# Writing out the expert loop of TensorE in the pass that always runs

## The chip, the cores and the metric

The program runs on one core of a Trainium2 chip, in one launch. The metric is the device time of that launch in microseconds (us). Below, TensorE is called PE, VectorE DVE, ScalarE ACT, and SyncE, which here issues every load and store, SP. A "quad" is the unit in which the expert stage works: four blocks of 128 hidden columns of one expert.

## The reference

The reference is a two-layer encoder trunk on one sequence of 256 tokens with a model width of 1024, all in float32. Layer 0 mixes the tokens with a bidirectional RWKV-7 recurrence and an attention over grouped heads, and ends with a dense SwiGLU network. Layer 1 mixes them with a gated linear attention and ends with eight experts, of which each token uses the two that its router scores highest. The change touches only these experts:

```python
def moe_swiglu(h, router, w_gate, w_up, w_down):
    logits = (hf @ router).astype(jnp.float32)
    top_val, top_idx = lax.top_k(logits, TOP_K)          # 2 of 8 experts for each token
    gates = jax.nn.softmax(top_val, axis=-1)
    ...
    def expert_block(inp):
        x_blk, e = inp
        return (jax.nn.silu(x_blk @ w_gate[e]) * (x_blk @ w_up[e])) @ w_down[e]
    ...
    y = jnp.zeros((T, D), h.dtype).at[row_tok].add((yb * row_gate[:, None]).astype(h.dtype))
```

Each expert has a gate, an up and a down matrix of 1024 x 3584, so all eight together are 8 x 3 x 1024 x 3584 numbers of 4 bytes, about 352 MB that have to be read.

## The kernel before

The kernel is written engine by engine: each engine has its own instruction list, and semaphores with explicit waits order them. The order of the work on each engine is the order of the Python code.

In the expert stage (PE's part from line 1891 on), an expert gets room for 96 tokens in one pass. The first pass, `Pass(0)`, always runs. If some expert was given more than 96 tokens, a second or third pass would follow; these stand behind an `If` on each engine (`all_passes`, line 1836). In the run shown they are jumped over.

Within a pass, an expert's 28 blocks of 128 hidden columns are taken four at a time: seven quads (`QUADS`) for each expert, 56 in all. One quad on PE is one call of `step`:

- three `phase` calls multiply the 96 gathered tokens with the gate and up columns of four blocks. The array is used in four strips of 32 columns, so that a weight load is 128 x 32 and three strips take one block while the fourth takes a share of another (line 1959, 64 products each; a float32 product shows as two in the trace's counts beside the program's list);
- `down` multiplies the previous quad's hidden rows with the down matrix (line 1986, 48 in the trace);
- `turn` transposes this quad's hidden rows (line 1968, 3);
- in the first quad of each expert after the first, `scatter` adds the expert before to the tokens' sums (line 1997, 8).

While PE does the next phases, ACT applies SiLU to the gate columns (line 2061), DVE multiplies by the up columns (line 2142) and copies the turned rows back (line 2146).

SP streams the weights. Each quad needs four "fronts" (gate and up columns of a block, 1024 KB, line 1776) and four "backs" (down rows, 512 KB, line 1780). There are two sets of buffers, for even and odd quads. SP reloads a front as soon as the phase that used it has signalled `phase_done`, and the backs as soon as `down` has signalled `down_e_done`: it runs two quads ahead of PE.

PE, ACT and DVE each have an engine loop (`Fori`) of three rounds, each of which covers 14 quads, that is two experts; the last two experts stand behind the loop, written out. SP has a loop of its own with a short body of two quads. The loops of the engines are not tied together other than by the semaphores. On PE the body begins with the second quad of an even expert and ends with the first quad of the next even expert (`step(i + 1, 0, 1)`, line 2037). Inside the loop, quad numbers are register values, so the waits of PE compare a semaphore with a register that has been computed from `i`. PE's loop is at line 2032.

The dense network of layer 0 also has a PE loop (line 1188): five rounds of four pairs with their down products, 288 matmuls in a round.

Of the kernel before, what the change touches and what calls it, by code (L numbers as in the profile page):

```python
# [19 lines left out]
E = 8  # L20
# [67 lines left out]
def program(nc, io):  # L88
# [13 lines left out]
    with ctx:  # L102
# [1788 lines left out]
        def moe_products(pe, at):  # L1891
            p, quads0, e0 = at.p, at.quads0, at.e0
# [55 lines left out]
            def phase(x, slots, parity, uses):  # L1948

                tile = BLOCK_TILE[x]  # L1950
                loaded, before = front_sem(parity, tile)
                each = 32 if tile == 1 else 16
                pe.wait_ge(loaded, uses * each + (before + each * (ALL_QUADS // 2 * p + 1)))
                out = ps[4 + x // 2][:, (x % 2) * S:(x % 2 + 1) * S]
                own, shared = front_home(parity, tile), front_home(parity, SHARED_TILE)
                for k in range(KT):
                    for strip in range(STRIPS + 1):
                        group, w = (strip, own) if strip < STRIPS else (x, shared)
                        last = nc.tensor.matmul(out[STRIP * strip:STRIP * (strip + 1)], slots[:, k, STRIP * group:STRIP * (group + 1)],  # L1959
                                                w[:, k * S:(k + 1) * S], start=(k == 0), stop=(k == KT - 1), skip_group_check=True,  # L1960
                                                tile_position=(0, STRIP * strip))
                last.then_inc(phase_done, 1)

            def turn(quad):

                pe.wait_ge(hidden_e_ready, quad + (quads0 + 1))
                for x in range(3):
                    last = nc.tensor.transpose(ps[4][:, x * P:(x + 1) * P], hidden_e[:, x], ident)  # L1968
                last.then_inc(turned_e, 1)
# [6 lines left out]
            def down(quad, parity, uses, first=False):  # L1976

                pe.wait_ge(back_loaded[2 * parity + 1], uses * 64 + 64 * (ALL_QUADS // 2 * p + 1))
                pe.wait_ge(turned_ready, quad + (quads0 + 1))
                for r in range(6):  # L1980
                    for strip in range(STRIPS + 1):
                        half, group, t = DOWN_STRIPS[strip][r]
                        begins = first and all(half != before[0] for before in DOWN_STRIPS[strip][:r])
                        rows = turned[:, t, STRIP * group:STRIP * (group + 1)] if t < 3 else turned[:, group, CAP:P]
                        w = back_home(parity, BLOCK_TILE[t] if t < 3 else SHARED_TILE)
                        last = nc.tensor.matmul(ps[half][STRIP * strip:STRIP * (strip + 1), :], rows, w[:, half * 512:(half + 1) * 512],  # L1986
                                                start=begins, stop=False, skip_group_check=True, tile_position=(0, STRIP * strip))
                last.then_inc(down_e_done, 1)

            def scatter(e, end=False):  # L1990

                pe.wait_ge(acc_zero, 4 + 4 * (p + 1))
                for half in range(2):
                    pe.wait_ge(y_split_ready, e * 2 + (2 * e0 + half + 1))
                    for t in range(TT):
                        for n in range(2):
                            last = nc.tensor.matmul(ps[SUM_BANK[2 * half + t]][:, :], (back_now_y if half else back_now)[:, t * P:(t + 1) * P],  # L1997
                                                    y_split[n][:, half * 512:(half + 1) * 512], start=False, stop=False,
                                                    skip_group_check=True)
                if end:  # L2000
                    last.then_inc(scattered, 1)

            def step(i, b, q, scattering=True):

                quad, here = i * (2 * QUADS) + (QUADS * b + q), QUADS * b + q
                slots = slots_of[b if q < QUADS else 1 - b]
                if q == QUADS:
                    pe.wait_ge(slots_ready, i * 2 + (e0 + b + 2))
                for n, x in enumerate(IN_TIME):
                    if n == 1:  # L2010
                        pe.wait_ge(turned_ready, quad + quads0)
                    phase(x, slots, here % 2, i * QUADS + here // 2)
                    if n == 0 and q == 1 and scattering:
                        scatter(i * 2 + (b - 1))
                down(quad - 1, (here - 1) % 2, i * QUADS + (here - 1) // 2, first=(q == 1))
                turn(quad)
# [12 lines left out]
            weigh_slots()  # L2029
            turn(0)  # L2030
            step(0, 0, 1, scattering=False)
            with pe.Fori(0, E // 2 - 1) as i:
                for q in range(2, QUADS + 1):
                    step(i, 0, q)
                for q in range(1, QUADS + 1):
                    step(i, 1, q)
                step(i + 1, 0, 1)
            last_pair = E // 2 - 1
            for q in range(2, QUADS + 1):
                step(last_pair, 0, q)  # L2040
            for q in range(1, QUADS):
# [146 lines left out]
        with nc.Block(no_gpsimd_drain=True) as block:  # L2188
# [5 lines left out]
            @block.tensor  # L2194
            def _(pe):
                project_out(pe, G_OUT1, T_OUT1, 4)
                def turn_res(n):
                    pe.wait_ge(out_added, 8 + 2 * (n // 2) + 2)
                    for k in range(4 * (n // 2), 4 * (n // 2) + 4):
                        last = nc.tensor.transpose(ps[n][:, (k % 4) * P:(k % 4 + 1) * P], xT[:, k, (n % 2) * P:(n % 2 + 1) * P], ident)  # L2200
                    last.then_inc(res_turned, 1)

                pe.wait_ge(router_ready, 1)
                for k in range(KT):
                    if k % 2 == 0:
                        pe.wait_ge(out_added, 8 + k // 2 + 1)
                    last = nc.tensor.matmul(ps[4][0:E, 0:S], router_gain[:, k * E:(k + 1) * E], xT[:, k], start=(k == 0), stop=(k == KT - 1))  # L2207
                last.then_inc(logits_t_ready, 1)
                for n in range(4):
                    turn_res(n)  # L2210
                pe.wait_ge(logits_t_copied, 1)
                for t in range(TT):
                    last = nc.tensor.transpose(ps[6][:, t * E:(t + 1) * E], logits_t[0:E, t * P:(t + 1) * P], ident[0:E, 0:E])
                last.then_inc(logits_ready, 1)
                keep_running(pe, 5, 7)
                pe.wait_ge(chosen_ready, 1)
                nc.tensor.matmul(ps[5][:, 0:E], cst("before"), chosen[:, 0], start=True, stop=True)
                nc.tensor.matmul(ps[5][:, E:2 * E], cst("ones"), chosen[:, 0], start=True, stop=False)
                nc.tensor.matmul(ps[5][:, E:2 * E], cst("before"), chosen[:, 1], start=False, stop=True)
                nc.tensor.matmul(ps[5][:, 2 * E:3 * E], cst("ones"), chosen[:, 0], start=True, stop=False)  # L2220
                nc.tensor.matmul(ps[5][:, 2 * E:3 * E], cst("ones"), chosen[:, 1], start=False, stop=True).then_inc(ranks1_ready, 1)
                keep_running(pe, 4, 7)
                all_passes(pe, moe_products)
# [195 lines left out]
```

## Time and profile before

| | us |
|---|---|
| median of three runs | 1585.83 (1585.44 to 1586.0) |
| the profiled execution's own time | 1581.32 |
| its span, first to last instruction | 1579.5 |
| PE busy | 1508.0 (95% of the span) |
| DVE busy | 462.9 (29%) |
| ACT busy | 364.6 (23%) |

The expert stage takes the last 940 us of the span, from about 640 us on. A view called "chain of waits" follows the work back from the last instruction: from each instruction to what released it, or to the one before it on the same engine. In it "issue" is time in which an engine waited for nothing that the profile shows. "Waits" lists who stood idle for whom. "Windows" gives busy times within stretches that one chooses, with the granted clock of PE as a share of full speed (PEclk) and the share of time in which the DMA engines were busy. A busy PE means that matmuls were in its pipeline; it says nothing on how fast they came.

### The profile page before, as it was taken

The page shows a single profiled execution, that of the slowest core. Times are in us where ns is not written, and L with a number is a line of the kernel's source. Part 1 is how long each engine was busy: PE and PEld are TensorE (multiplying, and loading weights), DVE is VectorE, ACT ScalarE, POOL GpSimd, SP SyncE. Part 2 cuts the span into 40 slices and gives each one's busy share as a digit, 9 for nine tenths or more (in the row PEclk, how much of TensorE's full clock was granted, in tenths as well). Part 3 has the DMA queues.
Part 4 walks back from the last instruction along what each step waited for, and adds up shares of the span by engine and source line. Part 5 has one row for each costly group of instructions (what it writes and reads, how often), then busy time and mean ns, then how long its engine had stood idle before and what let it go on. Part 6 is the DMA issues. An engine that isn't in the chain of part 4 may idle for free.

```text
span 1579.5 us, 44589 instructions
## 1 busy us (share of the span) xinstructions
PE 1508.0 (95%) x20400; PEld 1004.9 (64%) x20400; DVE 462.9 (29%) x729; ACT 364.6 (23%) x606; POOL 0.2 (0%) x4
## 2 busy tenths in 40 slices
PE   6998988999999889999999899999899999999997
PEld 6877878999989877545454445445445445454553
DVE  6876357655565863100100000100000100100101
ACT  4764245444354454000000000000000000000000
POOL 0000000000000000000000000000000000000000
PEclk9999999999999999999999999999999999999999
DMA  8003014545544106999999899999899999999992
GB/s 339 24 1 123 3 55 149 200 166 193 177 155 163 73 17 267 337 390 388 370 393 392 318 372 395 373 384 396 321 372 393 377 391 391 372 387 390 370 360 83
DMA packets 72446, 427.30 MB, mean 271 GB/s; under 512 B 8208, under 2 KB 8208, under 8 KB 38096
## 3 DMA queue, kind: packets, MB, share of 16 engines
q1 hardware_dynamic: 72272, 424.58, 70.3%
q8 instruction: 158, 2.59, 0.7%
q14 instruction: 16, 0.13, 0.0%
HBM read 423.50 MB, written 1.05 MB: 269 GB/s over the span
## 4 chain that ended last, share of the span: by engine, by line
PE 62%; issue 1%; DVE 0%; ACT 0%; DVEq 0%
PE bank L1959 38%; PE bank L1986 18%; PE bank L1968 2%; PE bank L1997 1%; PE bank L1919 1%; PE bank L156 1%; PE bank L157 0%; PE bank L158 0%; PE bank L1908 0%; PE bank L2207 0%; PE bank L1944 0%; ACT xn L2231 0%; DVE x_tok_low L2114 0%; ACT scratch L2233 0%; DVE xn L2186 0%
## 5 line engine op out<-in xcount | busy, mean ns | idle before, releaser
L1959 PE MATMUL bank<-ring,scratch 128*32 128x256 f32 x4224 | 302.5, 384 | 10.0 <-issue 10.0
L1986 PE MATMUL bank<-scratch 128*32 128x512 f32 x2688 | 299.5, 592 | 0.7 <-DVE scratch L2146 0.7
L1959 PE MATMUL bank<-ring,small 128*32 128x256 f32 x3840 | 296.7, 380 | 0.0
L1959 PEld LDWEIGHTS bank<-ring,scratch 128*32 128x32 f32 x4224 | 167.5, 111 | 94.0 <-issue 20.0
L2061 ACT ACTIVATE small<-bank 128x384 f32<-128x384 f32 x56 | 27.5, 491 | 840.9 <-PE bank L1959 840.9
L1959 PEld LDWEIGHTS bank<-ring,small 128*32 128x32 f32 x3840 | 161.2, 110 | 72.0 <-issue 6.1
L2142 DVE TENSOR_TENSOR small<-small,bank 128x384 f32<-128x384 f32 x56 | 31.1, 555 | 600.0 <-ACT small L2061 600.0
L1986 PEld LDWEIGHTS bank<-scratch 128*32 128x32 f32 x2688 | 88.6, 110 | 177.1 <-issue 167.7
L153 DVE TENSOR_TENSOR w_low<-ring,w_high 128x1024 fp32r<-128x1024 f32 x129 | 150.5, 1221 | 32.1 <-ACT w_high L150 32.0
L150 ACT ACTIVATE w_high<-ring 128x1024 fp32r<-128x1024 f32 x129 | 126.8, 1046 | 47.2 <-PE bank L158 37.4
L156 PE MATMUL bank<-x_high,w_high 128*128 128x256 f32 x416 | 122.8, 295 | 11.4 <-DVE x_low L153 7.2
L157 PE MATMUL bank<-x_low,w_high 128*128 128x256 f32 x416 | 119.0, 286 | 0.0
L158 PE MATMUL bank<-x_high,w_low 128*128 128x256 f32 x416 | 118.8, 286 | 0.0
L1959 PE MATMUL bank<-scratch,small 128*32 128x256 f32 x1536 | 113.3, 379 | 0.0
L2146 DVE COPY scratch<-bank 128x384 f32<-128x384 f32 x56 | 31.2, 558 | 248.8 <-PE bank L1968 248.8
L156 PE MATMUL bank<-x_gain_high,w_high 128*128 128x256 f32 x352 | 100.1, 284 | 0.6 <-DVE x_gain_low L309 0.6
L157 PE MATMUL bank<-x_gain_low,w_high 128*128 128x256 f32 x352 | 99.6, 283 | 0.0
L158 PE MATMUL bank<-x_gain_high,w_low 128*128 128x256 f32 x352 | 99.6, 283 | 0.0
L156 PEld LDWEIGHTS bank<-x_high,w_high 128*128 128x128 f32 x416 | 81.0, 195 | 16.8 <-issue 9.8
L1959 PEld LDWEIGHTS bank<-scratch,small 128*32 128x32 f32 x1536 | 63.1, 110 | 43.9
L1959 PE MATMUL bank<-scratch 128*32 128x256 f32 x1152 | 85.1, 379 | 0.0
L157 PEld LDWEIGHTS bank<-x_low,w_high 128*128 128x128 f32 x416 | 81.2, 195 | 0.8 <-issue 0.7
(353 smaller groups left out, 1759.0 us busy)
## 6 DMA issues: line engine op xcount, KB each, us to landing
ring<-in_w_moe SPq DMA_DIRECT2D x168, 1024.0 KB, 8.1
scratch<-in_w_moe SPq DMA_DIRECT2D x224, 512.0 KB, 6.5
scratch<-in_w_moe SPq DMA_DIRECT2D x56, 1024.0 KB, 8.6
ring<-in_w_ffn SPq DMA_DIRECT2D x22, 1536.0 KB, 6.2
ring<-in_w_in SPq DMA_DIRECT2D x15, 1536.0 KB, 7.5
ring<-in_w_out SPq DMA_DIRECT2D x6, 1536.0 KB, 6.5
scratch<-in_x SPq DMA_DIRECT2D x2, 512.0 KB, 3.9
out_y<-xn SPq DMA_DIRECT2D x4, 256.0 KB, 2.8
```

Source lines behind the costliest of these rows:

```text
L150: return nc.scalar.activation(dst, src, ACT.Copy)
L153: return nc.vector.tensor_tensor(dst, src, high.bitcast(f32), sub)
L156: nc.tensor.matmul(out, left[0], right[0], start=start, stop=False, **flags)
L157: nc.tensor.matmul(out, left[0], right[1], start=False, stop=False, **flags)
L158: return nc.tensor.matmul(out, left[1], right[0], start=False, stop=stop, **flags)
L1919: last = nc.tensor.matmul(ps[GATHER_BANK[k % 4]][:, 0:HALF * CAP].rearrange("p (e c) -> p e c", e=HALF), x_tok_split[n][:, t, k * P:(k + 1 ...
L1959: last = nc.tensor.matmul(out[STRIP * strip:STRIP * (strip + 1)], slots[:, k, STRIP * group:STRIP * (group + 1)], w[:, k * S:(k + 1) * S], ...
L1968: last = nc.tensor.transpose(ps[4][:, x * P:(x + 1) * P], hidden_e[:, x], ident)
L1986: last = nc.tensor.matmul(ps[half][STRIP * strip:STRIP * (strip + 1), :], rows, w[:, half * 512:(half + 1) * 512], start=begins, stop=Fals ...
L2061: nc.scalar.activation(hidden_e, two_banks[:, :, 0:P], ACT.Silu).then_inc(silu_e_ready, 1)
L2142: nc.vector.tensor_tensor(hidden_e, hidden_e, two_banks[:, :, P:2 * P], mul).then_inc(hidden_e_ready, 1)
L2146: nc.vector.tensor_copy(turned.rearrange("p a b -> p (a b)"), ps[4][:, 0:3 * P]).then_inc(turned_ready, 1)
```

## The change

Only the code of PE's pass changes. The loop's body is given a name, `pair_of_experts(i)`. In pass 0 it is called from Python three times with the numbers 0, 1 and 2, so that PE's instruction list holds the body three times in a row, with no loop around it and with numbers in place of registers. In the passes behind the `If`, PE keeps the loop. ACT, DVE and SP keep their loops in every pass.

```diff
             turn(0)
             step(0, 0, 1, scattering=False)
-            with pe.Fori(0, E // 2 - 1) as i:
+            def pair_of_experts(i):
+
                 for q in range(2, QUADS + 1):
                     step(i, 0, q)
                 for q in range(1, QUADS + 1):
                     step(i, 1, q)
                 step(i + 1, 0, 1)
+
             last_pair = E // 2 - 1
+            if p == 0:
+                for pair in range(last_pair):
+                    pair_of_experts(pair)
+            else:
+                with pe.Fori(0, last_pair) as i:
+                    pair_of_experts(i)
             for q in range(2, QUADS + 1):
                 step(last_pair, 0, q)
```

PE's list at the end of the loop's body before: `down` (L1986) and `turn` (L1968) of the body's last quad, then the loop's count and its branch (L2032), and behind the branch the first quad after the loop. `bank` is the accumulator memory, `ring` and `scratch` hold weights and gathered tokens.

```order
L1986 MATMUL bank<-scratch 32x512 x24
L1966 REGISTER_ALU
L1968 MATMUL bank<-const,small 128x128 x3
L2032 REGISTER_ALU
L2032 COMPARE_AND_BRANCH
L1959 MATMUL bank<-ring,scratch 32x256 x96
L1986 MATMUL bank<-scratch 32x512 x24
```

The same place on PE now, at the end of the first copy of the body; the second copy follows.

```order
L1986 MATMUL bank<-scratch 32x512 x24
L1968 MATMUL bank<-const,small 128x128 x3
L1959 MATMUL bank<-ring,scratch 32x256 x96
L1986 MATMUL bank<-scratch 32x512 x24
L1968 MATMUL bank<-const,small 128x128 x3
```

The branch and the two register operations are gone, and the matmuls stand in the same order. In the loop the branch was taken twice, back to the body's first instruction, and fell through at the end of the third round. The other place is the body's beginning on PE. Before, an unconditional branch leads into the loop, and register operations and register waits (shown as ISA) stand between the matmuls of the first quad:

```order
L1968 MATMUL bank<-const,small 128x128 x3
L2032 UNCONDITIONAL_BRANCH
L2032 ISA
L1959 MATMUL bank<-ring,scratch 32x256 x32
L2011 ISA
L1953 ISA
L1959 MATMUL bank<-ring,scratch 32x256 x32
L1953 REGISTER_ALU
L1959 MATMUL bank<-ring,scratch 32x256 x32
L1978 ISA
L1986 MATMUL bank<-scratch 32x512 x24
```

PE at the same place now:

```order
L1968 MATMUL bank<-const,small 128x128 x3
L1959 MATMUL bank<-ring,scratch 32x256 x96
L1986 MATMUL bank<-scratch 32x512 x24
L1968 MATMUL bank<-const,small 128x128 x3
L1959 MATMUL bank<-ring,scratch 32x256 x32
```

The waits are carried by the matmuls themselves now, against constants; the matmuls did not move against each other.

## Rows read from the trace of the kernel before

**Rows 1.** The page: its first line, and the instruction queue (packets, MB, share).

```profile
span 1579.5 us, 44589 instructions
...
q8 instruction: 158, 2.59, 0.7%
```

**Rows 2.** Waits of PE, 640 to 1580 us: total us, times, longest.

```profile
PE bank L1959 <- issue: 10.0, 4, 3.7
```

**Rows 3.** Chain of waits near 890 us: start, us, what.

```profile
890.74 3.71 issue
894.45 4.10 PE bank L1959 x42
898.55 1.57 issue
...
914.14 1.86 PE bank L1959 x31
```

**Rows 4.** Chain of waits near 1128 us.

```profile
1128.11 3.67 issue
...
1135.96 1.09 issue
...
1151.09 0.98 PE bank L1959 x13
```

**Rows 5.** The whole chain, at the loop's entry and at its exit.

```profile
660.16 0.48 PE bank L1968 x3
660.64 10.50 PE bank L1959 x192
...
676.77 10.50 PE bank L1959 x192
...
1364.58 0.48 PE bank L1968 x3
1365.06 10.50 PE bank L1959 x192
...
1381.18 10.50 PE bank L1959 x192
```

**Rows 6.** Windows: rounds 1 to 3, behind the loop, after a pause, dense network.

```profile
660.64:890.74 230.10, 230.10 (x3419) 114.67 (x3418) 18.26 (x32) 12.09 (x24) 0.00 (x0) 1.00 0.99 384
890.74:1128.11 237.37, 232.09 (x3418) 116.60 (x3418) 18.25 (x32) 12.09 (x24) 0.00 (x0) 0.99 0.97 373
1128.11:1365.06 236.95, 232.19 (x3423) 116.65 (x3426) 18.25 (x32) 12.10 (x24) 0.00 (x0) 0.99 0.97 374
1365.00:1560.25 195.25, 195.25 (x2923) 97.15 (x2923) 14.67 (x26) 9.11 (x19) 0.00 (x0) 1.00 0.91 349
898.55:914.14 15.59, 14.03 (x205) 8.05 (x208) 0.56 (x1) 0.49 (x1) 0.00 (x0) 0.98 0.71 247
277.40:443.00 165.60, 165.60 (x1383) 165.60 (x1382) 97.19 (x116) 70.38 (x96) 0.00 (x0) 1.00 0.52 185
```

**Rows 7.** Waits of SP's queue in the loop, 660.64 to 1365 us.

```profile
SPq L1776 <- PE bank L1959: 341.0, 126, 8.3
SPq L1780 <- PE bank L1986: 165.2, 42, 4.1
```

**Rows 8.** Fronts, issue to landing, 660.64-776, 776-890.74, 1440-1530 us.

```profile
DMA to landing us min/median/max: 6.3/8.1/10.1
...
DMA to landing us min/median/max: 6.6/8.7/10.2
...
DMA to landing us min/median/max: 6.8/8.4/10.4
```

**Rows 9.** SP's issues in order of time: the shared front near 886 us.

```profile
885.84 0.33 SPq L1776 DMA_DIRECT2D scratch<-in_w_moe  x1
```

**Rows 10.** Waits behind a sequencer: SP at the end; PE in the whole span.

```profile
SPq L2188 <- PEq L2188: 0.3, 1, 0.3
...
PE bank L156 <- PEq L1612: 1.9, 1, 1.9
```

## The prediction

> **What bounds the kernel now.** I began with PE's waits in the expert stage, 640 to 1580 us [rows 2]. Apart from two short ones behind the last quad there is one row: PE stood idle 10.0 us in four pieces, and what ended them is "issue", which means that nothing in the profile was waited for, no semaphore and no transfer. So over the whole stage PE sets the pace, and four holes are all it loses.
>
> Then the chain of waits, to see where the holes are [rows 3, 4]. They come in two pairs, at 890.74 (3.71 and 1.57 us) and at 1128.11 (3.67 and 1.09 us). The reader is to see that these are the starts of the second and the third round of PE's loop: the branch at the body's end, taken backwards, is what lies before each. At the loop's entry (660.64) and where the branch falls through at its end (1365.06) the same chain has no hole: `turn` ends and the first phase begins at once [rows 5].
>
> Last, the windows of the three rounds [rows 6]. Each round is the same 14 quads. The first takes 230.10 us with PE busy in all of them; the second takes 237.37, the third 236.95. The 12 quads written out behind the loop show again no idle PE, at the pace of the first round.
>
> **The change part by part.**
>
> *The two backward branches go.* The undisturbed time of one quad is 676.77 - 660.64 = 16.13 us in the loop and 1381.18 - 1365.06 = 16.12 behind it [rows 5]. The quad behind the first backward branch lasts from 890.74 to 914.14, that is 23.40 us [rows 3], so 7.28 over. The quad behind the second lasts from 1128.11 to 1151.09, 22.98 us [rows 4], so 6.86 over. Sum 14.14 us. The rounds say the same: 237.37 - 230.10 = 7.27 and 236.95 - 230.10 = 6.85, sum 14.12 [rows 6]. This is more than the 10.0 us of "issue", because between the two holes PE is called busy while it is fed slowly: 42 products take 4.10 us [rows 3], where 192 take 10.50 [rows 5], so 42 should take 2.30. The first quad's account is then 3.71 + 1.57 + 1.80 = 7.08 of 7.28, and the rest is spread over the next products.
>
> I read this as code loading: instructions are brought by a queue of their own, 158 packets and 2.59 MB [rows 1], and after a jump back to a body of 3418 matmuls and as many weight loads [rows 6] its beginning has to be brought again, at first more slowly than PE uses it up. The neighbouring case is the dense network's loop, with 288 matmuls in a round: 165.60 us of it, 1383 matmuls or nearly five rounds, have PE busy throughout [rows 6]. So a backward branch by itself costs next to nothing, and the long body is what makes it dear.
>
> By the Trainium skill ("Runtime: NRT & Kernel Launch", Instruction fetch mechanics) PE holds some 2048 instructions, loads follow in straight order, and a taken branch to code that is no longer held stalls until it is fetched; the body of some 6800 would not be held and the dense one of 576 would, which both rows bear out, and the sum stays 14.1.
>
> *Two more copies of the body come.* Their price is whether straight code keeps up with PE. The nearest rows are the same quads in straight order: round 1, which is run through for the first time, and the 12 quads behind the loop [rows 6], both without a hole and with the DMA engines as busy as ever. I take 0. The other end would be that all of what is saved returns, 14.1; it is the second rival.
>
> *Register operations and register waits go.* In the loop they stand between matmuls, and yet a quad takes 16.13 us inside and 16.12 where they are absent [rows 5]. They lie beside PE's running matmuls: 0, and at most 14 x 3 x 0.01 = 0.4 us.
>
> *What is late next.* PE comes to quads 16 and 30 some 7 us earlier against the loads. A load is issued when PE sets its buffer free, so SP moves with PE: in the loop it waited 341.0 and 165.2 us for PE and for nothing else [rows 7]. The tightest front is the shared one: freed last in a quad and needed first two quads later. In the quad before the first pause it was issued at 885.84 [rows 9]; without the pause its use begins at 890.74 + 16.12 = 906.86, so it has 21.0 us, and the longest landing is 10.4 [rows 8]. 10.6 us are spare, so 0. DVE and ACT finish their round a quad before PE does, so their own branches do not fall on PE's holes; PE's waits name neither of them inside the loop [rows 2]. 0.
>
> *The end.* PE still jumps over the two later passes; these moved in its list, so where they lie in what is being loaded changes. At the end SP waited 0.3 us for PE's sequencer [rows 10], so a slower or faster jump can show. I have no row for this jump itself; the nearest is a block change of PE, 1.9 us [rows 10]. I take 0 and keep -1.9 to +1.9.
>
> **The sum** against the profiled execution: span 1579.5 - 14.1 = 1565.4 [rows 1], and with the 1.8 us that lie around it (1581.32 - 1579.5) 1567.2. The median of the runs shown is 1585.83, 4.5 above the profiled execution. I keep that offset: 1585.83 - 14.1 = 1571.7 us. Bounds: a gain of only the idle 10.0 us gives 1575.8; all of the 14.1 and 1.9 more at the end gives 1569.8.
>
> **The rivals.**
>
> *The loads become the bound (slower).* For it: the DMA engines are busy 0.99 of round 1, and in the stretch after a pause only 0.71 [rows 6], so the pauses are where the loads catch up, and they go. If loading a quad took longer than PE's 16.12 us, landings would grow from quad to quad. They do a little: the median is 8.1 us in the first half of round 1 and 8.7 in the second [rows 8], 0.6 in some 7 quads, 0.09 a quad. Over the 54 quads that now follow without a pause this makes 4.6 us, under the 10.6 spare. PE would wait from 0.2 us a quad on (10.6 / 54). To end slower than before by more than 0.2% (3.2 us), 10.6 + 14.1 + 3.2 = 28 us would have to pile up, 0.52 us a quad, six times what is seen; then the time is 1589 or more. Against it: after the last pause the 12 quads to the end show a median of 8.4, no higher than in round 1 [rows 8], and SP's waits end with PE alone.
>
> *The pause is not the branch's (no change).* The holes would belong to bringing in this stretch of code, and the straight list would have them at some other place, or the dense loop's free branch [rows 6] says that a branch costs nothing and something unseen in quads 16 and 30 does. Then the time stays 1585.8. Against it: the same quads are run at the entry and behind the exit without a hole [rows 5], and the holes stand only where the branch was taken.
>
> By the Trainium skill ("Advanced Engine Details and Errata", Control Flow Timing) a compare-and-branch takes about 108 ns, so two would be worth 0.2 us, and the time by that 1585.6. The dense loop agrees with that figure and the two quads' 7.28 and 6.86 us do not, which is why I give this little.
>
> *Half of it.* Code loading keeps pace with PE only just, and one or two smaller holes come with the straight list: 4 to 7 us gained, 1579 to 1582.
>
> **How the numbers follow.** The forecast, 1571.7, has a chance of 0.88; half of it 0.05; no change 0.05; the loads 0.02. From the bounds of the first the range is 1569.4 to 1576.0: the gain's two ends, 0.4 us of spread of the runs shown below, and nothing of the rivals, which together hold 0.12. What a measurement here can tell from no change is about 0.2%, 3.2 us. Faster by more than that: the first two cases, 0.93. Within it: 0.05. Slower: 0.02.
>
> **What would show it.** Right: PE has no "issue" left in the expert stage; three times 14 quads take 230.1 us each; the chain passes from `turn` into the next phase at both old branch places as it did at 660.64; the DMA share stays at 0.99 through all 54 quads; landings stay under 11 us. Step wrong: a hole of some us anywhere in the 42 quads (straight code doesn't keep up); PE waiting for a transfer, with landings growing from copy to copy (the loads); PE's sequencer named at the end with more than 2 us (the jump). The forecast as a whole falls if the median is above 1576.

## The result and the profile after

| | before, us | after, us | ratio, 95% interval |
|---|---|---|---|
| first comparison, median | 1585.72 (1585.44 to 1586.0, 4 runs) | 1566.04 (1562.9 to 1566.69, 4 runs) | 0.9882 [0.9868, 0.9895] |
| second comparison | 1586.28 (13 runs) | 1567.22 (4 runs) | 0.989 [0.9859, 0.9921] |
| third comparison | 1583.25 (9 runs) | 1567.86 (5 runs) | 0.9904 [0.9888, 0.9919] |
| profiled execution of the first | 1581.32, span 1579.5 | 1566.1, span 1564.3 | |

The kernel became faster, by 19.7 us in the first comparison, 19.1 in the second and 15.4 in the third. Forecast were 14.1 us and 1571.7, with a range from 1569.4 to 1576.0, and the measured time lies below that range. In the profiled executions alone the difference is 15.2.

The page of after begins so; the last of these lines is the instruction queue's (packets, MB, share), as in [rows 1]:

```profile
span 1564.3 us, 44453 instructions
...
PE 1502.3 (96%) x20400; PEld 1000.0 (64%) x20400; DVE 462.8 (30%) x729; ACT 364.6 (23%) x606; POOL 0.2 (0%) x4
...
q8 instruction: 154, 2.52, 0.6%
```

PE executes the same 20400 matmuls. Its waits from 640 us to the end, the view of [rows 2], now hold only the two short ones behind the last quad; the row of "issue" is gone:

```profile
PE bank L1997 <- DVE y_low L2145: 1.7, 1, 1.7
PE bank L1986 <- DVE scratch L2154: 0.7, 1, 0.7
```

The chain of waits at the two places of [rows 3, 4] (start, us, what), around 889 and 1119 us:

```profile
888.92 0.48 PE bank L1968 x3
889.40 10.50 PE bank L1959 x192
899.90 5.15 PE bank L1986 x48
905.05 0.48 PE bank L1968 x3
...
1119.02 0.48 PE bank L1968 x3
1119.50 10.50 PE bank L1959 x192
1129.99 5.15 PE bank L1986 x48
```

`turn` (L1968) ends and the next phase (L1959) begins at once, and the quad lasts 905.53 - 889.40 = 16.13 us. The windows of the three rounds, which answer to the first three of [rows 6] (the last three figures of a line are the granted clock of PE, the DMA share and GB/s):

```profile
659.28:889.40 230.12, 230.12 (x3423) 114.73 (x3426) 18.26 (x32) 12.10 (x24) 0.00 (x0) 1.00 1.00 383
889.40:1119.49 230.09, 230.09 (x3423) 114.73 (x3426) 18.25 (x32) 12.09 (x24) 0.00 (x0) 1.00 0.99 386
1119.49:1349.59 230.10, 230.10 (x3423) 114.75 (x3426) 18.25 (x32) 12.09 (x24) 0.00 (x0) 1.00 1.00 385
```

All three take what the first round took before. Over the three rounds, then, the two profiles differ by the 14.1 us of the forecast; the rest of their 15.2 lies outside: the first round begins 1.4 us earlier (659.28 in place of 660.64), and what follows the third is 0.3 us longer. So the question left by the result is not in these two profiles: where do the other 4.5 us of the medians come from?

The loads did not become the bound. Fronts from issue to landing, in the first 117 us of the loop, in its last 109, and in the 75 us near the end, as in [rows 8]:

```profile
DMA to landing us min/median/max: 6.9/8.2/10.4
...
DMA to landing us min/median/max: 6.8/8.7/9.9
...
DMA to landing us min/median/max: 5.9/8.3/10.0
```

There is no growth over the 54 quads, although the DMA engines are busy 0.99 to 1.00 of the three rounds.

### The profile page after: what moved, and what is told of

Same layout as the page of the kernel before. It is cut to its first block, busy times and chain, and to the rows that moved or that the text cites. A ratio compares the mean times of both kernels' runs of the same rounds, so it can differ in the third digit from the quotient of the medians.

```text
span 1564.3 us, 44453 instructions
## 1 busy us (share of the span) xinstructions
PE 1502.3 (96%) x20400; PEld 1000.0 (64%) x20400; DVE 462.8 (30%) x729; ACT 364.6 (23%) x606; POOL 0.2 (0%) x4
## 4 chain that ended last, share of the span: by engine, by line
PE 62%; DVE 0%; ACT 0%; issue 0%; DVEq 0%
PE bank L1959 38%; PE bank L1986 18%; PE bank L1968 2%; PE bank L1997 1%; PE bank L1919 1%; PE bank L156 1%; PE bank L157 0%; PE bank L158 0%; PE bank L1908 0%; PE bank L2215 0%; PE bank L1944 0%; ACT xn L2239 0%; DVE x_tok_low L2122 0%; ACT scratch L2241 0%; DVE xn L2194 0%
## 5 line engine op out<-in xcount | busy, mean ns | idle before, releaser
L1986 PE MATMUL bank<-scratch 128*32 128x512 f32 x2688 | 298.7, 592 | 0.7 <-DVE scratch L2154 0.7
L1959 PE MATMUL bank<-ring,scratch 128*32 128x256 f32 x4224 | 298.6, 382 | 0.0
L1959 PE MATMUL bank<-ring,small 128*32 128x256 f32 x3840 | 296.7, 380 | 0.0
L1959 PEld LDWEIGHTS bank<-ring,scratch 128*32 128x32 f32 x4224 | 164.4, 110 | 83.0 <-issue 6.2
L1959 PEld LDWEIGHTS bank<-ring,small 128*32 128x32 f32 x3840 | 161.2, 110 | 72.0 <-issue 6.1
L1986 PEld LDWEIGHTS bank<-scratch 128*32 128x32 f32 x2688 | 87.6, 110 | 177.7 <-issue 168.2
L1959 PE MATMUL bank<-scratch,small 128*32 128x256 f32 x1536 | 113.3, 379 | 0.0
L1959 PEld LDWEIGHTS bank<-scratch,small 128*32 128x32 f32 x1536 | 63.1, 110 | 43.9
L1959 PE MATMUL bank<-scratch 128*32 128x256 f32 x1152 | 85.1, 379 | 0.0
```

## The experiments

In all of them a "pause" is what the first quad behind a taken branch lasts longer than 16.12 us. The "entry" is the start of the second quad of the first expert, where PE's loop began before.

**The two kernels again, for more profiles.** No edit.

> The kernel before, once more, for a second profile. The gain was 19.7 us by the medians and 14.1 in the two profiles from the first expert quad on, so some 4.5 us of the median of before lie outside what its one profiled execution (1581.3) shows. Theory 1, the branches: a typical execution pays more for each backward branch than that one did; time 1585.7, rounds 2 and 3 of PE's loop near 239.5 each (9.4 over round 1), first expert quad behind the loop's entry at 660 to 661 us as before. Theory 2, the front: rounds 2 and 3 stay at 237 (7 over), and the loop is entered some 4.5 us later, near 665 us. Theory 3, the end: loop and front as profiled, and the stretch behind the last matmul 4.5 us longer than 9 us.

> The kernel after, once more. Theory 1 (branches): 1566, all rounds 230.1, loop entry 659 to 661 us. Theory 2 (front): 1566 with the entry at 659, that is the written-out list for some reason has the shorter front in most executions; a run near 1562 would have its 4 us in the front too. Theory 3 (end): 1566, end stretch 9 us.

> The kernel before, a third profile. If its pauses differ from one execution to the next (7.3 and 6.9 in the first profile, 10.3 and 7.6 in the second), these lie between 6.9 and 10.5 each and the sum between 14 and 20; the loop's entry between 659 and 664 us. If the second profile was the odd one: 14.1 again.

> The kernel before, a fourth profile. So far every profiled time is the loop's entry (659 to 663 us) plus the pauses (14.0, 14.2 and 17.9 us in three profiles of before) plus 906 to 907 us. If the missing 4.5 us of the forecast are pauses, the pauses of this and the next two looks spread from 14 to 20 and average over 15.5 while the entry averages the same as in after (659.3 and 661.6). If they are the front, the pauses stay at 14 and the entry averages 663 or more.

> A fifth profile of before; as for the fourth: pauses of 14 to 20 with the entry at 659 to 663 (pauses vary), or pauses of 14 with an entry of 663 or more (front).

> A sixth profile of before; as for the fourth: pauses of 14 to 20 with the entry at 659 to 663 (pauses vary), or pauses of 14 with an entry of 663 or more (front).

> The kernel after against before on this chip, in five rounds: if a typical execution pays 16 to 19 us for the two backward branches, before less after is 16 to 19 here too, with no pause in this profile; if the two pauses of the first profile (14.1) are typical and the rest was the front's chance, 14 to 15.

Each line of the table is one profiled execution; entry and pauses are read from its chain of waits, and the rest is its time less these two.

| execution | time | entry | pauses | rest |
|---|---|---|---|---|
| before, first | 1581.32 | 660.6 | 7.3 + 6.9 | 906.5 |
| b_again | 1586.95 | 662.6 | 10.3 + 7.6 | 906.5 |
| b_look2 | 1582.32 | 661.3 | 7.1 + 6.8 | 907.1 |
| b_look3 | 1589.43 | 663.2 | 10.4 + 9.5 | 906.3 |
| b_look4 | 1583.53 | 659.2 | 10.1 + 8.0 | 906.2 |
| b_look5 | 1582.57 | 660.9 | 8.0 + 7.3 | 906.4 |
| after, first | 1566.1 | 659.3 | none | 906.8 |
| a_again | 1568.75 | 661.6 | none | 907.1 |
| a_look2 | 1568.34 | 661.4 | none | 907.0 |

The rest is the same within 0.9 us for both kernels, so entry and pauses are all that varies. The entry spreads over 4 us in before (mean 661.3) and over 2.4 in after (mean 660.8): the part ahead of the experts, which the change does not touch, differs from one execution to the next. The two pauses of a profile spread from 14.0 to 19.9 us in sum, mean 16.5, and the first profile had nearly the shortest. The end has no part in it; that theory falls. The theory of a front that is longer by 4.5 us falls too, since the entry of before averages only 0.5 us later. What is left is pauses of 14 to 20 us, and a chance of some 2 us in the entry either way. The last expectation missed: the third comparison gives 15.4 us, between its two cases. Over all timed runs of the two kernels before has a mean of 1584.8 us (55 runs) and after one of 1566.9 (13 runs), 18.0 apart.

How a long pause looks is best seen in the chain of b_look3 behind its first branch, against [rows 3]:

```profile
892.81 0.48 PE bank L1968 x3
893.28 3.40 issue
896.69 2.77 PE bank L1959 x42
899.46 3.57 issue
903.03 10.91 PE bank L1959 x147
```

The same two holes, behind `turn` and behind 42 products. The first hole is no longer than it was, the second is 3.57 in place of 1.57, and the 147 products behind it take 10.91, where the pace of [rows 5] (192 in 10.50) makes 8.04.

The windows over these products show what makes them slow. First the 42 and the 147 products of the first profile, then those of b_look3:

```profile
894.45:898.55 4.10, 4.10 (x42) 1.88 (x43) 0.00 (x0) 0.00 (x0) 0.00 (x0) 0.66 0.94 372
900.11:908.30 8.19, 8.19 (x151) 5.97 (x154) 0.00 (x0) 0.00 (x0) 0.00 (x0) 1.00 0.63 205
...
896.69:899.46 2.77, 2.77 (x42) 1.47 (x43) 0.00 (x0) 0.00 (x0) 0.00 (x0) 1.00 1.01 346
903.03:913.94 10.91, 10.91 (x151) 6.80 (x154) 0.00 (x0) 0.00 (x0) 0.00 (x0) 0.75 0.46 147
```

It is PE's clock: behind a hole the granted clock falls from 1.00 to 0.50 (from 2.4 to 1.2 GHz) for some us. In b_look2 it is 0.50 over all of the 5.32 us of the 42 products. At 1.00 the 42 products take 2.77 us and the 147 take 8.19; 10.91 x 0.75 is 8.18. So a pause has two parts: the holes, and products at the lower clock behind them. An estimate, time x (1 - granted clock) summed over the products of the quads behind the two branches, gives the clock 2.8 to 6.2 us of a profile's pauses; the holes make 8.4 to 12.4, and some 1.2 remain.

When the clock falls matters too. In the first profile it falls while the 42 products run, and the second hole is then shorter. In b_look3 it is still down behind the second hole, and the 147 products pay for it. In six of the twelve first quads behind a branch the 147 products run at full clock, and these pauses are 6.8 to 7.6 us; in the other six, part of them run at the lower level, and the pauses are 8.0 to 10.4. The 147 products so differ by up to 2.7 us, while the second hole, where there is one, ends 8.6 to 9.9 us after the branch: the clock makes the larger part of the spread.

**One backward branch in place of two.** The first body is written out, the loop covers the other two.

```diff
             if p == 0:
-                for pair in range(last_pair):
-                    pair_of_experts(pair)
+                pair_of_experts(0)
+                with pe.Fori(1, last_pair) as i:
+                    pair_of_experts(i)
             else:
```

> First body written out, then PE's loop over the other two: one backward branch in place of two. Theory 1 (a typical branch costs 9.8): 1575.9. Theory 2 (front or placement, branch 7.1): 1566 + 7.1 = 1573.1 if the front goes with code that is written out at all, 1585.7 - 7.1 = 1578.6 if it goes with a loop being there. One pause only in the chain, at the start of the third round.

Measured 1573.21 us (ratio to before 0.9928 [0.9899, 0.9957]), 6.0 over after's 1567.22 on the same chip. The chain near 1121 us shows the only pause:

```profile
1121.29 3.41 issue
1124.70 5.35 PE bank L1959 x64
1130.05 0.25 issue
1130.30 7.11 PE bank L1959 x128
...
1143.04 3.14 PE bank L1959 x53
```

The quad lasts 1143.04 - 1121.29 = 21.75 us, a pause of 5.63. The time came out where the second theory had it, but neither theory foresaw why: this branch is cheaper than any of the twelve in the six profiles of before. What differs is where the body lies in PE's list, and the second hole comes behind 64 products and is nearly gone; the granted clock is 0.68 over the 64 products and 1.00 behind the second hole. That raised the next two theories, placement and competition.

**The body moved by 108 and by 60 instructions.** Before, with the loop as it was; the dummy matmuls with which PE bridges the router's work ahead of the experts become more and smaller ones.

```diff
-                keep_running(pe, 5, 7)
+                keep_running_narrow(pe, 20, 7)
...
-                keep_running(pe, 4, 7)
+                keep_running_narrow(pe, 16, 7)
```

`keep_running_narrow` issues the same kind of matmul with 32 x 64 in place of 128 x 256. The kernel with 60 has the first of the two edits only.

> Before, with PE's nine dummy matmuls ahead of the expert stage (256 columns each) replaced by 36 shorter and narrower ones, 108 instructions more and about the same time; the loop's beginning so lies 108 instructions further on. Two backward branches as before. Theory P (placement): the pause depends on where in a block of code the branch lands; the second hole of before, some 42 products after the first, is the landing block's end, and 108 instructions further on that end is out of reach, so each pause is like the one of one_branch, 5.6 to 6.6, and the time 1578 to 1580. Theory Q (competition): the pause depends on how long code loads wait among weight loads, wherever the branch lands: 7 to 10 each, 1583 to 1587.

> As the kernel with 108 more instructions, but 60 more: only the first five dummies are replaced. Theory P: the landing block ends some 14 products after the branch in place of 42, the second hole comes at once and nothing is hidden behind the first products: 9 to 11 each, 1586 to 1589. Theory Q: no different from before, 7 to 10 each, 1583 to 1587.

Before takes 1583.08 us on this chip (19 runs). Moved by 108, the kernel takes 1576.37 us (0.9955 [0.994, 0.997] of before), less than the 1578 to 1580 of the theory of placement; moved by 60, 1588.52 (1.0034 [1.0013, 1.0055]), inside its 1586 to 1589. In the chains behind the first branch, first with 60:

```profile
892.35 3.37 issue
895.72 1.06 PE bank L1964 x12
896.77 4.41 issue
901.18 11.42 PE bank L1964 x178
```

and with 108:

```profile
889.32 3.69 issue
893.01 10.57 PE bank L1964 x192
903.58 5.15 PE bank L1991 x48
```

(L1964 and L1991 are the lines 1959 and 1986 here.) A product is a weight load and a matmul, so 60 instructions are 30 products: the second hole moved from behind 42 products to behind 12, just 30 earlier. With 108 more it would have moved past the branch's target, and it is gone. The pauses are 10.0 and 11.3 us with 60, and 3.8 and 5.2 with 108, where 9 to 11 and 5.6 to 6.6 had been expected. So code is brought in blocks, and the second hole stands where the block in which the branch lands ends: the next block is not there yet. The theory of placement holds, with a price for the good place that is lower than it gave; the theory that the place plays no part falls.

The Trainium skill ("Advanced Engine Details and Errata", ISA Cache) has lines of 16 KB, 256 instructions; 131 packets for 2.15 MB in the kernel with short loops below are 16.4 KB each and agree.

The two pauses with 108 also show the clock's part by itself. Their only holes are alike, 3.69 and 3.63 us, and the 192 products behind them are not:

```profile
893.01:903.58 10.57, 10.57 (x196) 6.64 (x200) 0.00 (x0) 0.00 (x0) 0.00 (x0) 1.00 0.90 318
...
1126.81:1138.91 12.10, 12.10 (x196) 6.65 (x200) 0.00 (x0) 0.00 (x0) 0.00 (x0) 0.87 0.77 269
```

Behind the first the clock stays up, behind the second it falls, and the 1.5 us between the two pauses are these products. Why it fell once and not the other time, no run shows.

**Half the weight traffic.** Before, with half the bytes in each load from the second use of a buffer on. The other half of each matrix is left out, so the result is not the reference's, and only the time is of use.

```diff
-                    load_back(sp, parity, tile, i * 8 + (4 * parity + tile))
+                    load_back(sp, parity, tile, i * 8 + (4 * parity + tile), D if first else D // 2)
...
-                        load_front(sp, parity, tile, i * 8 + (8 + 4 * parity + tile))
+                        load_front(sp, parity, tile, i * 8 + (8 + 4 * parity + tile), D)
```

> Before, where the loads of the expert weights after the first two quads bring only the first half of each front and back (the rest of a buffer keeps older weights); PE's work is the same. Theory Q: with half the traffic a code load waits less: each pause 4 to 5 us, time near 1576. Theory P: 7 to 10 each as before, two holes at the same products, 1581 to 1587.

Measured 1573.07 us in one run, and in its chain:

```profile
889.63 1.65 issue
891.28 2.77 PE bank L1959 x42
894.06 0.83 issue
894.88 8.19 PE bank L1959 x147
```

The holes stand at the same products as in [rows 3], for the body lies where it lay, and are 1.65 and 0.83 us in place of 3.71 and 1.57; the pauses are 3.2 and 3.5 us, less than the theory of competition gave and about half of the shortest before. The window of its first round has the DMA engines busy 0.62 of the time:

```profile
660.00:890.00 230.00, 229.63 (x3414) 114.35 (x3406) 18.13 (x33) 12.07 (x24) 0.00 (x0) 1.00 0.62 194
```

So both theories hold a part: the place of the body decides how many blocks PE has to stand still for, and the weight loads lengthen each of these stops. The second hole ends 5.3 and 5.6 us after the branch here, in place of 8.6 to 9.9. Part of the gain is the clock's: the 42 and the 147 products take 2.77 and 8.19 us, as at full clock, behind both branches. That the holes of before differ from one execution to the next because of what else stands in the DMA engines is likely by this, but not shown.

**Short loops.** After, with quads 2 to 5 of each of the six experts as a loop of two rounds of two quads.

```diff
+                def four_quads(b):
+
+                    with pe.Fori(0, 2) as j:
+                        for first in (2, 3):
...
+                short = p == 0
+                if short:
+                    four_quads(0)
-                for q in range(2, QUADS + 1):
+                for q in range(6 if short else 2, QUADS + 1):
                     step(i, 0, q)
```

(and the same for the other expert of the pair.)

> Written out as after, but in each of the six experts of the three bodies quads 2 to 5 run as a PE loop of two rounds of two quads: six backward branches, each to a body of 486 matmuls. If a long body that is no longer held makes the branch dear: 1566 to 1567, no pause at the six places. If a backward branch itself breaks the loading of code: six times 7 to 10 us, 1608 to 1625.

Measured 1568.6 us, a little over the 1566 to 1567 expected (0.9901 [0.987, 0.9932] of before, against after's 0.989 [0.9859, 0.9921] on the same chip); the two cannot be told apart. PE's waits from 640 us on are those of after, and the page shows fewer code loads:

```profile
PE bank L1997 <- DVE y_low L2164: 1.7, 1, 1.7
PE bank L1986 <- DVE scratch L2173: 0.7, 1, 0.7
...
q8 instruction: 131, 2.15, 0.5%
```

Six backward branches to bodies of 486 matmuls cost nothing that can be seen. The second rounds were not brought again: 131 packets in place of the 154 of after. It is the long body, not the branch.

## Why the prediction was wrong

**The bound and the place of the holes: right.** PE sets the pace through all 56 quads, and the only holes lay behind the two taken branches. After has none.

**The mechanism: right for the holes, wrong for the slow products.** A taken branch to a body that is no longer held has its code brought again. The instruction queue agrees: PE's list holds the body two times more in after, and yet 154 packets are brought against 158 in before. The short loops show the branch free where the body is short, as the dense network's loop had suggested, while the twelve branches in the six profiles of before cost 6.8 to 10.4 us each. The rival in which the branch is not to blame falls. So does the figure of 108 ns for a branch (the Trainium skill, "Advanced Engine Details and Errata", Control Flow Timing) as its whole price where the body is long.

The step that fails here is "between the two holes PE is called busy while it is fed slowly", 1.80 us for 42 products. Of these 1.33 are the clock's: the products take 4.10 us at a granted clock of 0.66, and 2.77 at 1.00, so that 0.47 remain. A cue stood in [rows 6], where the second and third round have a granted clock of 0.99 and the first one of 1.00. The sum of the first profile did not suffer, as it was taken from the length of whole quads. But the clock's part differs from one execution to the next, and the price was taken for a fixed one.

**The price of the two branches: right for the execution from which it was taken, too small as a price.** The 7.28 and 6.86 us went, to 0.1 us, in the profile after. But they were one draw. Five more profiles of the same kernel gave 14.0 to 19.9 us in sum; over all six the mean is 16.5. The bounds I set, 10.0 and 14.1 plus 1.9 for the end, were bounds on how to read one trace, and said nothing about another execution.

**The sum: this step failed.** "I keep that offset: 1585.83 - 14.1 = 1571.7 us." I had seen that all three timed runs lay some 4.5 us above the profiled one, and carried the difference over as if it belonged to the way of timing. The profiled execution was only a quick one: of the 55 timed ones of before five are quicker than 1581.32. In after no such offset shows, 1566.1 for the profiled execution against a median of 1566.04. In the profiles time is entry plus pauses plus 906 to 907 us, and whatever part of the 4.5 us was pauses goes with the branches. The other half of the sum, which I wrote down and did not use, was the better forecast: 1567.2 us for the profiled execution with its pauses taken out, and after's medians in the three comparisons are 1566.04, 1567.22 and 1567.86. A cue was in sight: the timed runs lay from 1585.44 to 1586.0, and 1581.32 is seven times that spread below them.

How the 4.5 us of the first comparison divide cannot be read, as its timed runs left no trace. With 906.7 for the rest, 1585.7 means entry plus pauses of 679.0, which the pauses seen (up to 19.9) and the entries seen (659.2 to 663.2) can make up in several ways. That pauses have the larger part is an inference from the table: the pauses' mean is 2.4 us above the first profile's, the entry's 0.6.

**Straight code keeps up, register operations are free, the loads have slack: right.** The three rounds take 230.1 us each, with 16.12 or 16.13 for a quad without `scatter`, and the longest landings in the stretches shown are 10.4 us. The rival of the loads falls: the landings do not grow. The rival "half of it" shows nowhere.

**The end: right.** From the last `scatter` to the end of the span it is 11.0 us in before (1579.5 - 1568.50) and 11.3 in after (1564.3 - 1553.03).

## What to carry to other kernels

A loop whose body is too long to be held pays for each taken branch with stretches in which the engine waits for nothing the profile shows; writing it out, or keeping the body short, both take these away. Where a busy PE is slow behind such a hole, read the granted clock of that stretch before calling it slowly fed. The price of a stall of this kind differs between executions, and one profile gives one draw of it: before carrying a gap between the profiled and the timed executions through a forecast, ask whether it can lie in the very thing that is removed.

## What the runs showed of the hardware

The price of a backward branch depends on where its target lies: 60 instructions more in front of the loop made the two pauses 21.3 us, 108 more made them 9.0, against 14.0 to 19.9 for the same code unmoved. It depends on the data traffic too: 6.7 us at half the weight loads. And a body of 486 matmuls with as many weight loads is held from one round to the next, while one of 3418 is not.

The price has a second part in PE's clock. Behind holes of 3 to 5 us it mostly fell to 0.50 for some us; behind a hole of 3.69 us in the kernel moved by 108 it did not, nor behind the holes of 0.8 to 1.7 us with half the loads.

In the two moved kernels the second branch costs more than the first by 1.3 and 1.5 us, and the slower clock makes nearly all of it. In before the first costs more than the second in all six profiles; in four of them the clock is down over the 147 products behind the first. Why the clock falls when it does stays open.
